# Two feed-forward layers: activations kept once in float32, split in the down projections; loops written out

### What is the reference?

```python
x = x + mixed
h = rms_norm(x, norm2_g[layer])
gate, val = jnp.split(h @ w_up[layer], 2, axis=-1)          # (1024, 2 * 2816)
gate = jax.nn.silu(causal_depthwise_conv(gate, ffn_dw_w[layer], ffn_dw_b[layer]))
x = x + (gate * val) @ w_down[layer]                         # (2816, 1024)
...
v = rmsnorm(h, norm_ffn_w[l])
gate = causal_depthwise_conv_2(v @ w_gate[l], conv_w[l], conv_b[l])
h = h + (jax.nn.silu(gate) * (v @ w_up[l])) @ w_down[l]
return rmsnorm(h, final_norm_w)
```

### Which lines change?

The product of gate and value goes to `act_t`, one float32 buffer of 22 tiles; `a_hi` and `a_lo` are gone. A ring of four slots in `tt` holds the high and low part of a tile: ScalarE writes the high part (`split_hi`), VectorE the low part (`split_lo`). Tiles 0 to 3 are split in the last quad, on ScalarE behind the wait for the last unit and its `lead`, on VectorE behind the second tile's convolution and ahead of the scaling of the value banks. The others are split in the down projections, each when the tile four before it has been used. All `Fori` loops of the feed-forward parts become Python loops. `gfin` is loaded after the last weights. The diff also brings another form of the up projections (`sevenfold`, `cross`, `keep`), which `NC = (11, 11)` leaves without a single call; it and its helpers are cut below. The waits `wait_lo`, `wait_used` and `wait_raw` then stand for the same semaphores and counts as before.

```diff
+NC = (11, 11)
+NS = tuple(NUP - n for n in NC)
...
-        a_hi = sb("a_hi", [P, KF, SEQ], F32R)
-        a_lo = sb("a_lo", [P, KF, SEQ], F32R)
+        with ExitStack() as between:
+            sb("u_gap", [P, 12, SEQ], stack=between)
+            u_hi = sb("u_hi", [P, KD, SEQ], F32R, stack=between)
+        act_t = sb("act_t", [P, KF, SEQ])
+        tt = sb("tt", [P, 16, SEQ], F32R)
...
+        def split_tile(k):
+
+            return tt[:, 8 + 2 * (k % 4), :], tt[:, 9 + 2 * (k % 4), :]
...
+            def split_hi(lay, k):
+
+                act.wait_ge(s_gv, KF * lay + k + 1)
+                if k >= 4:
+                    wait_used(act, (U_DOWN2 if lay else U_DOWN) + k - 4)
...
+                act.activation(split_tile(k)[0], act_t[:, k, :], ACT.Copy).then_inc(s_ahi, 1)
...
                     for c in range(4):
-                        act.wait_ge(s_used, u0 + 4 * i + c + 1)
+                        wait_used(act, u0 + 4 * i + c)
                         if c < 2:
                             act.wait_ge(s_scaled, 2 * j0 + c + 1)
-                            if wait:
-                                act.wait_ge(s_alo, j0 + c - 1)
-                            tap0(c)
-                        leads(c)
+                            if j0:
+                                act.wait_ge(s_gv, j0 + c - 1)
+                            tap0(i, c, c)
+                        lead(u0 + 4 * i + 4 + c)
                         if c >= 1 and c < 3:
-                            silu(c - 1)
-                        if c == 3:
-                            hi(0)
+                            silu(i, c - 1)
+                        if c == 3 and i == NUP - 1:
+                            for k in range(4):
+                                split_hi(lay, k)
                         turn(c)
-                    hi(1)
                     turn(4)
...
+            def down(lay, n, u0, more):
+                for c in range(KF):
                     if c < KF - 4 or more:
-                        lead(u0 + c + 4)
+                        if c < KF - 2:
+                            lead(u0 + c + 4)
+                    if c < KF - 4:
+                        split_hi(lay, c + 4)
...
+            def split_lo(lay, k):
+                dve.wait_ge(s_ahi, KF * lay + k + 1)
+                hi, lo = split_tile(k)
+                dve.tensor_tensor(lo, act_t[:, k, :], hi.bitcast(F32), ALU.subtract).then_inc(s_alo, 1)
...
                     for c in range(2):
+                        wait_used(dve, u0 + 4 * i + c)
                         scaled(c)
+                        tap1(i, c, c)
+                        tap2(i, c, c)
+                    if i == NUP - 1:
+                        for k in range(4):
+                            split_lo(lay, k)
...
                     for c in range(2):
+                        wait_used(dve, u0 + 4 * i + 2 + c)
                         scaled(2 + c)
                         dve.wait_ge(s_silu, j0 + c + 1)
                         dve.wait_ge(s_scaled, 2 * j0 + 3 + c)
-                        dve.tensor_tensor(cv[:, c, :], cv[:, c, :], ps[:, 2 + c, :], ALU.mult).then_inc(s_gv, 1)
+                        dve.tensor_tensor(act_t[:, 2 * i + c, :], cv[:, c, :], ps[:, 2 + c, :],
+                                          ALU.mult).then_inc(s_gv, 1)
...
+                for k in range(4, KF):
+                    split_lo(lay, k)
...
+                hi, lo = split_tile(k)
                     if lay:
-                        hi, lo = a_hi[:, k, :], a_lo[:, k, :]
...
+                for k in range(KF - 2):
+                    ktile(u0 + k, k, first=(k == 0))
```

More of the change, by code:

```diff
@@ L25, with block_of, on_vector, is_down @@
 NEG = -1e30
-U_IN, U_OUT, U_UP, U_DOWN = 0, 20, 28, 72
-TURN_BANK = (6, 7, 4, 5)
-U_IN2, U_OUT2, U_UP2, U_DOWN2, U_END = 94, 116, 124, 168, 190
+KH = KD // 2
+NH = SEQ // 2
+DK = DM // 2
+NC = (11, 11)
+NS = tuple(NUP - n for n in NC)
+NB = 7
+U_IN, U_OUT, U_UP = 0, 20, 28
+U_DOWN = U_UP + 4 * NC[0] + NB * NS[0]
+U_IN2 = U_DOWN + KF
+U_OUT2 = U_IN2 + 22
+U_UP2 = U_OUT2 + 8
+U_DOWN2 = U_UP2 + 4 * NC[1] + NB * NS[1]
+U_END = U_DOWN2 + KF
+TURN_BANK = (6, 7, 4, 5)
+FIRST_BLOCK = (U_UP + 4 * NC[0], U_UP2 + 4 * NC[1])
+def block_of(u):
+    for lay, end in enumerate((U_DOWN, U_DOWN2)):
+        if FIRST_BLOCK[lay] <= u < end:
+            g, j = divmod(u - FIRST_BLOCK[lay], NB)
+            return g + lay * NS[0], j
+    return None
+def on_vector(u):
+    return block_of(u) is not None and block_of(u)[1] in (1, 3, 5)
+def is_down(u):
+    return U_DOWN <= u < U_IN2 or U_DOWN2 <= u < U_END
+def is_flat(u):
+    return is_down(u) or block_of(u) is not None
+def unit_counts():
+    own = {False: 0, True: 0}
+    lo, used = [], []
+    for u in range(U_END):
+        own[on_vector(u)] += 1
+        lo.append(own[on_vector(u)])
+        used.append(u + 1 - sum(block_of(b) is not None for b in range(u + 1)))
+    return lo, used
+LO_COUNT, USED_COUNT = unit_counts()
+def raw_counts():
+    pairs, firsts = [0, 0], [0, 0]
+    at = []
+    for u in range(U_END):
+        slot = (u // 2) % 2
+        alone = u < 4 or block_of(u) is not None
+        if u % 2 == 0 and alone:
+            firsts[slot] += 16
+            at.append((True, slot, firsts[slot]))
+        else:
+            if u % 2 == 0 or alone:
+                pairs[slot] += 16
+            at.append((False, slot, pairs[slot]))
+    return at
+RAW_AT = raw_counts()
+ROW, SUM, CROSS = (0, 1), (2, 3), (4, 5)
+Y_BANK = (6, 7)
+DOWN_BANK = (2, 3, 0, 1, 4, 5, 6, 7)
+PIECES = 4
 C_N1, C_N2, C_NM, C_NF = 0, 8, 16, 24
@@ L192, in hybrid_blocks_kernel @@
         s_lo = sem("s_lo")
+        s_lod = sem("s_lod")
+        s_prep = sem("s_prep")
+        s_neg = sem("s_neg")
+        s_tb = sem("s_tb")
+        s_tf = sem("s_tf")
+        s_th = sem("s_th")
+        s_tl = sem("s_tl")
+        s_q = sem("s_q")
+        s_qc = sem("s_qc")
+        s_c = sem("s_c")
         s_used = sem("s_used")
@@ L407, in _, with one_block, up @@
                 pair(U_OUT // 2 + n, cols(w_out, 256 * n))
[L409 to L412, removed]
-            def down(w, u0):
[L415 to L420, removed]
+            def one_block(u, src):
+                alone, slot, _ = RAW_AT[u]
+                wait_lo(sp, u - 4)
+                if not is_flat(u - 4):
+                    wait_lo(sp, u // 2 * 2 - 3)
+                sp.dma_start(unit_raw(u, True).rearrange("p (k n) -> p k n", k=KH),
+                             src.rearrange("(k p) n -> p k n", p=P)).then_inc((s_first if alone else s_raw)[slot], 16)
+            def up(lay, gate, val, v0, u0):
+                for i in range(NC[lay]):
+                    pair(u0 // 2 + 2 * i, cols(gate, 256 * i))
+                    pair(u0 // 2 + 1 + 2 * i, cols(val, v0 + 256 * i))
+                for i in range(NC[lay], NUP):
+                    u = u0 + 4 * NC[lay] + NB * (i - NC[lay])
+                    n = slice(256 * i, 256 * i + 256)
+                    v = slice(v0 + 256 * i, v0 + 256 * i + 256)
+                    for j, src in enumerate((blocks[0, :, n], gate[0, 0:DK, n], gate[0, DK:DM, n], blocks[1, :, n],
+                                             blocks[3, :, n], val[0, DK:DM, v], blocks[2, :, n])):
+                        one_block(u + j, src)
+            def down(w, u0):
+                for i in range(KF // 2):
+                    pair(u0 // 2 + i, rows(w, 2 * i))
+            up(0, w_up, w_up, DFF, U_UP)
             down(w_down, U_DOWN)
@@ L472, in _, with rest @@
                 pool.tensor_tensor(rstd[:, t:t + 1], stat[:, t:t + 1], mhalf[:, t:t + 1], ALU.pow).then_inc(s_r0, 1)
[L474 to L479, removed]
-            def rests(u0, n):
[L483 to L489, removed]
+            def rest(at):
+                pool.wait_ge(s_hi, at + 1)
+                flat = is_flat(at)
+                pool.tensor_tensor(unit_view(w_lo, at, flat), unit_raw(at, flat),
+                                   unit_view(w_hi, at, flat).bitcast(F32), ALU.subtract).then_inc(s_lo, 1)
+            def rests(u0, n):
+                for u in range(u0, u0 + n):
+                    if not on_vector(u):
+                        rest(u)
             def inverse_root(n):
@@ L522, in _ @@
             rests(U_UP + 3, 1)
-            rests(U_UP + 4, 40)
-            rests(U_DOWN, 22)
+            for n, u in enumerate(range(U_UP + 4, U_IN2)):
+                rests(u, 1)
             rests(U_IN2, 2)
@@ L787, in projected @@
                         gain_hi(n, gcol, u0 + 4, range(1))
+                    if m == 4 and NS[lay]:
+                        for k in range(KH):
+                            act.activation(b12[:, k, :], xT[:, k, NH:SEQ], ACT.Copy,
+                                           scale=par[:, 0, gcol + k:gcol + k + 1]).then_inc(s_tb, 1)
+                    if m == 6 and NS[lay]:
+                        cross_hi(4 * (lay if NS[0] else 0) + 1)
                 gain_hi(n, gcol, u0 + 4, range(1, KD))
```

(264 more changed lines are left out.)

203 lines of the change are left out of this document (120 added, 83 removed).

### What did one profiled run look like?

One profiled execution on the slowest core, in us unless ns is written; L12 is line 12 of the kernel. 1 busy time (PEld: TensorE's weight loads), 2 busy tenths in 40 slices (PEclk: granted clock), 3 DMA queues, 4 the chain that ended last, 5 costly groups with the idle time before them and its releaser, 6 DMA issues. The chain is left out here.

```text
span 1205.4 us, 16445 instructions
## 1 busy us (share of the span) xinstructions
PE 1181.6 (98%) x6228; PEld 954.1 (79%) x6228; DVE 574.7 (48%) x847; ACT 497.3 (41%) x763; POOL 484.4 (40%) x256
## 2 busy tenths in 40 slices
PE   7999999999999999999999999999999999999997
PEld 6877768788888888888787767778888888888886
DVE  5999973354445444000565577943445444440003
ACT  6256575333333333212455646653433333331213
POOL 3540033644443444444673210027343444444443
PEclk9999999999999999999899999999999999999999
DMA  5422021233332233222232211213333233322321
GB/s 181 140 81 93 3 70 35 71 105 104 104 101 92 85 104 105 101 75 103 70 114 70 70 37 36 73 35 105 105 104 104 70 104 104 115 88 94 105 70 70
DMA packets 86683, 105.46 MB, mean 87 GB/s; under 512 B 2052, under 2 KB 79211, under 8 KB 86635
## 3 DMA queue, kind: packets, MB, share of 16 engines
q1 hardware_dynamic: 86474, 104.53, 26.2%
q10 hardware_dynamic: 160, 0.26, 0.1%
HBM read 102.43 MB, written 2.10 MB: 87 GB/s over the span
## 5 line engine op out<-in xcount | busy, mean ns | idle before, releaser
L478 POOL TENSOR_TENSOR w_lo<-w_raw,w_hi 128x1024 fp32r<-128x1024 f32 x176 | 423.8, 2411 | 577.9 <-ACT w_hi L592 506.5
L1630 PE MATMUL ps<-h_hi,w_hi 128*128 128x512 f32 x936 | 370.8, 396 | 1.3 <-DVE w_lo L1079 0.6
L1631 PE MATMUL ps<-h_lo,w_hi 128*128 128x512 f32 x936 | 364.9, 390 | 0.0
L1632 PE MATMUL ps<-h_hi,w_lo 128*128 128x512 f32 x936 | 364.8, 390 | 0.0
L592 ACT ACTIVATE w_hi<-w_raw 128x1024 fp32r<-128x1024 f32 x190 | 200.1, 1055 | 328.2 <-PE ps L1632 146.3
L1630 PEld LDWEIGHTS ps<-h_hi,w_hi 128*128 128x128 f32 x936 | 175.8, 188 | 45.1 <-issue 7.6
L1632 PEld LDWEIGHTS ps<-h_hi,w_lo 128*128 128x128 f32 x936 | 175.8, 188 | 37.3
L1631 PEld LDWEIGHTS ps<-h_lo,w_hi 128*128 128x128 f32 x936 | 175.9, 188 | 35.1 <-issue 0.5
L1305 DVE TENSOR_TENSOR ps<-ps,rbs 128x512 f32<-128x512 f32 x88 | 61.5, 699 | 172.1 <-PE ps L1632 171.6
L805 ACT ACTIVATE cv<-ps,par 128x512 f32<-128x512 f32 x44 | 34.3, 779 | 184.1 <-DVE ps L1305 162.3
L1271 DVE TENSOR_TENSOR xT<-xT,ps 128x512 f32<-128x512 f32 x24 | 16.4, 685 | 155.1 <-PE ps L1949 106.7
(11 more groups left out here) (300 smaller groups left out, 1605.6 us busy)
## 6 DMA issues: line engine op xcount, KB each, us to landing
w_raw<-in_w_up SPq DMA_DIRECT2D x33, 1024.0 KB, 5.1
w_raw<-in_w_down SPq DMA_DIRECT2D x22, 1024.0 KB, 4.8
w_raw<-in_w_in SPq DMA_DIRECT2D x19, 1024.0 KB, 5.2
w_raw<-in_w_gate SPq DMA_DIRECT2D x11, 1024.0 KB, 5.2
w_raw<-in_w_out SPq DMA_DIRECT2D x8, 1024.0 KB, 5.2
xtok<-in_x SPq DMA_DIRECT2D x4, 512.0 KB, 4.7
w_raw<-in_w_in SPq DMA_DIRECT2D x4, 512.0 KB, 6.2
out_dram<-obuf SPq DMA_DIRECT2D x8, 256.0 KB, 2.3
```

The lines of the kernel that those rows point to most:

```text
L478: pool.tensor_tensor(unit_view(w_lo, at, down), unit_raw(at, down), unit_view(w_hi, at, down).bitcast(F32), ALU.subtract).then_inc(s_lo, 1)
L1630: pe.matmul(ps[:, bank, :], whi, hi, start=first, stop=False, skip_group_check=True)
L1631: pe.matmul(ps[:, bank, :], whi, lo, start=False, stop=False, skip_group_check=True)
L1632: mm = pe.matmul(ps[:, bank, :], wlo, hi, start=False, stop=last, skip_group_check=True)
```

### How fast was the old version?

| what | value |
|---|---|
| time, median of 3 runs | 1205.66 us (1204.97 to 1205.77) |
| profiled execution | span 1205.4 us, 16445 instructions |
| TensorE matmul (PE) | 1181.6 us busy, 98%, 6228 matmuls |
| VectorE (DVE) | 574.7 us, 48% |
| ScalarE (ACT) | 497.3 us, 41% |
| GpSimd (POOL) | 484.4 us, 40% |
| DMA | 105.46 MB, mean 87 GB/s |
| `w_lo` subtraction, L478 POOL | 2411 ns mean, x176 |
| `w_hi` copy, L592 ACT | 1055 ns mean, x190 |
| scaling by the norm, L1305 DVE | 699 ns mean, x88 |
| gate times value, L1322 DVE | 0.69 us each |
| `a_lo` subtraction, L1325 DVE | 676 / 2073 / 2876 ns min / median / max, x44 |

### Did it help?

Run time went up by 1.1%.

| what | before | after |
|---|---|---|
| time, median | 1205.32 us (1204.90 to 1205.77, 4 runs) | 1219.33 us (1218.10 to 1219.81, 4 runs) |
| ratio | | 1.0109, interval 1.0095 to 1.0123 |
| profiled execution | span 1205.4 us, mean granted clock 0.995 | span 1218.1 us, mean granted clock 0.991 |
| TensorE idle before the first down matmul | none | 4.30 us in each layer |
| VectorE busy | 574.7 us | 606.2 us |

A forecast was written before the change was run, and what follows sets the result against it. TensorE, busy 98% of the span, was taken to bound the kernel. A 4.5 us stall plus 3.4 us of low clock made 7.9 us per layer, 15.8 us for two: 1221.5 us, range 1215.5 to 1225.5 us.

The forecast's parts named there:

- the split work moved off the up loop: Up loop: two small operations per tile leave ScalarE and VectorE; no gain, as TensorE waited for neither.
- the hardware loops written out: Feed-forward loops written out: gives nothing, as matmuls already follow at 0.227 us.
- A stall of 4.5 us at the start of each down projection: Turn from up to down projections: TensorE waits for tile 0's split and starts near 1082.8 us, 4.5 us lost.
- A wait for the last product of gate and value: Early down projection: last gating products end about 1087.8 us, TensorE 0.8 us too early at full clock; slower matmuls hide it.
- A fall of the clock behind each stall: After each new stall: half clock as behind the old 2.02 us idle, 3.4 us of lost work per layer.
- The strongest way to the other side: Existing stall and its half clock (5.4 us) vanish, first splits early enough to cost almost nothing: 1201 us; chance of faster 0.03.

### Why was the prediction right, and where a term was mis-sized?

The change made the kernel 14.0 us slower, 1205.32 to 1219.33 us; 1221.5 us was forecast.

- **The main cause is where four high parts stand in ScalarE's program.** The high parts of the first four activation tiles are made behind the wait for the last up unit and behind a weight copy. TensorE therefore stands idle at the start of each down projection, 4.30 us in each layer. With these four copies moved up by two weight units and nothing else changed the kernel took 1205.42 us against 1205.46 us before: the whole cost is there.
- **No gain was forecast from the split work moved off the up loop: right.** TensorE is busy 98% of the span before the change and never waited for a split, which is the making of a tile's high and low part. VectorE's subtractions even became longer, 2.48 us against a median of 2.07 us, as each now meets one of GpSimd's, and in the down loops that stayed hidden.
- **Nothing was forecast from the hardware loops written out: right.** Matmuls followed each other at 0.227 us in the hardware loops and do so without them; the kernel with the four copies moved up ties with the kernel before.
- **A stall of 4.5 us at the start of each down projection: right, measured 4.46 us.** It consists of 1.06 us of weight copy, 0.5 us until the high part is done, and a subtraction on VectorE that took 2.44 us beside GpSimd's, with short steps between them. With the high parts ahead of the copy the first down matmul was 1.69 us late instead of 4.46 us, the subtraction ran undisturbed, and the time was 1209.86 us.
- **A wait for the last product of gate and value, hidden by the slow clock: right, its size at full clock too large.** In the changed kernel it did not show. With the idle filled by 19 matmuls whose result is thrown away, the clock stayed up and the wait showed, 0.33 us in the first layer, where 0.8 us had been estimated. The estimate let the last product end 5.2 us behind the first subtraction; in the profiles it ended 4.6 us behind it.
- **A fall of the clock behind each stall, 3.4 us per layer: the mechanism right, the size too large.** At the two turns from the up to the down projections the profile shows 1.7 and 2.4 us lost, 4.1 us where 6.8 us had been put in. That is the term that moved the forecast too high. The 3.4 us were taken from the granted clock around one fall in the old trace, where it was low for 6.8 us, all of it under work. In the first layer it was now low for 3.4 us; in the second for 6.8 us, but 2.0 us of it passed while TensorE was idle anyway. Even the old fall did not cost 3.4 us in the end: the kernel with the splits moved up has the same idle without a fall, and is 2.4 us quicker over that place: 3.2 us are lost under the low clock, and a later wait gives 0.8 us back.
- **Falls of the clock elsewhere had no term.** By the granted clocks they are why the spans differ by 12.7 us and the medians by 14.0 us. The next table gives the two stretches that hold the turns, from the starts of TensorE's matmuls in the profiles:

| stretch, us | before | after | splits moved up | wait filled | splits ahead of the copy |
|---|---|---|---|---|---|
| last up matmul of layer 1 to the last matmul ahead of the 2.0 us idle | 122.40 | 128.60 | 122.40 | 127.53 | 124.67 |
| last up matmul of layer 2 to the last matmul of all | 119.68 | 126.51 | 119.68 | 124.77 | 121.95 |

The change adds 6.20 and 6.83 us there, 13.0 us. With the wait filled 10.2 us are added, so at the turns the low clock costs 2.8 us more than running through on the wasted matmuls. The kernel with the four high parts made two weight units earlier (splits moved up) adds nothing, and its profile has no fall of the clock among its matmuls: its span is 1202.8 us, and the 15.2 us from there to the 1218.1 us of the change are the 13.0 us, 1.5 us for a fall in the attention, and 0.8 us for the one behind the idle of 2.0 us. The median before lies nearer to such an execution than to the profiled one, as most executions of that kernel had a mean granted clock of 0.997 to 0.999, and the profiled one 0.995. About 1 of the 14.0 us is therefore left for falls elsewhere. In which code they lay in the executions that were not profiled is not recorded.

The strongest way to the other side was that the old idle of 2.0 us behind the first layer loses its low clock and the first splits turn out early. It did not come: the splits were late, and the old idle still had its low clock in the profile of the changed kernel, though a shorter one. It is absent in the profiles of the kernels with the splits moved up and with the wait filled, with the same idle.

### What carries over to other kernels?

When work is delayed "to where it is needed", look at the first item: the steady loop has slack, its start has none, and a tile whose input was ready hundreds of microseconds ago still waits for whatever stands ahead of its copy in an engine's program. Cost the start from the old timeline, one engine after the other, with the length that an operation has beside its neighbours and not alone. Then add the clock: here an idle of 4.3 us cost 1.7 and 2.4 us more behind it, about half as much again.

### What did the runs show of the hardware?

- The same idle of 2.02 to 2.05 us, in code that all five kernels share, was followed by half clock in three profiles (before, after, splits ahead of the copy) and by none in two (splits moved up, wait filled). The two rows below are from the kernel with the splits moved up, which kept the clock; in the kernel before, the clock was 0.50 from 596.6 to 603.4 us behind it. The two idles of 4.3 us both met half clock, and both idles of 1.5 us kept the clock. An idle of 0.93 us in the attention was followed by half clock in the profile of the change, 0.5 us after it ended, and by none in the other four. One profile of each kernel is little to build on.

```profile
596.67 1.05 PE L2087 MATMUL ps<-ones,htmp 128*128 128x1 f32 x8 [2.03 <-POOL htmp L634]
```

```profile
594.00:604.00 10.00, 7.97 (x37) 6.07 (x36) 6.61 (x7) 2.60 (x4) 7.67 (x5) 1.00 0.01 2
```

- How long the low clock lasted varied too: 6.8 us behind the idle of 2.0 us before the change and 3.4 us after it, 3.4 and 6.8 us at the two turns of the changed kernel. The cost was about half of the part that fell under matmuls, unless a later wait took some of it up. The Trainium skill (TensorE: Matmul & The Clock Gate, section "HAM oscillation — how this bites in real kernels") describes waits between pieces of work as bringing the clock down again and again. The trace agrees in that both new waits of 4.3 us did so, at 1.7 and 2.4 us apiece; with the waits shortened to 1.5 us neither did.
- VectorE's subtraction 128x512 took 0.68 us alone. In the changed kernel's down loops it started 0.47 us behind the start of a GpSimd subtraction of 2.41 us and took 2.48 us, each time. Where VectorE came first, it was GpSimd's that grew, to 2.94 us.
